# The second recurrence's masked blocks, multiplied in two tiles of 64 weight columns

**Trace summary.** One profiled execution on the slowest core, in us unless ns is written; L12 is line 12 of the kernel. 1 busy time (PEld: TensorE's weight loads), 2 busy tenths in 40 slices (PEclk: granted clock), 3 DMA queues, 4 the chain that ended last, 5 costly groups with the idle time before them and its releaser, 6 DMA issues.

```text
span 1364.8 us, 18673 instructions
## 1 busy us (share of the span) xinstructions
PE 1254.1 (92%) x7084; PEld 1076.4 (79%) x7084; DVE 482.8 (35%) x830; ACT 594.9 (44%) x878; POOL 905.2 (66%) x937
## 2 busy tenths in 40 slices
PE   3998999999999999998998888889888999999997
PEld 2897998898767888787988887667667977788775
DVE  6376335853354111103355552332234132211101
ACT  2463133324444544435443334444446444544533
POOL 0679334423376888785996665458788966688785
PEclk9999799999999999999999999899999999999999
DMA  8655113312364555554643423234545634455552
GB/s 321 189 156 139 47 52 103 93 32 78 93 216 154 173 186 186 174 191 125 177 149 108 121 96 124 77 123 132 184 162 147 194 124 139 154 185 185 186 179 99
DMA packets 182905, 196.34 MB, mean 144 GB/s; under 512 B 7416, under 2 KB 141856, under 8 KB 182688
## 3 DMA queue, kind: packets, MB, share of 16 engines
q1 hardware_dynamic: 178336, 186.37, 43.5%
q10 hardware_dynamic: 4480, 8.78, 2.0%
HBM read 194.06 MB, written 1.06 MB: 143 GB/s over the span
## 4 chain that ended last, share of the span: by engine, by line
PE 73%; DVE 9%; POOL 6%; ACT 5%; issue 5%; DMA 1%; POOLq 0%; ACTq 0%; DVEq 0%; SPq 0%
PE ps L617 19%; PE ps L619 18%; PE ps L618 18%; PE ps L614 16%; POOL wlo L2383 6%; PE ps L622 3%; DVE hE L1661 3%; DMA raw<-in_ada_w 1%; ACT hE L1148 1%; ACT whi L1148 1%; DVE acc L1669 1%; DVE gt L1661 1%; ACT L1148 1%; DVE x L1669 1%; DVE AD L2216 1%
## 5 line engine op out<-in xcount | busy, mean ns | idle before, releaser
L2383 POOL TENSOR_TENSOR wlo<-raw,whi 128x256 fp32r<-128x256 f32 (+1 forms) x904 | 893.9, 1020 | 371.0 <-ACT whi L1148 363.4
L1148 ACT ACTIVATE whi<-raw 128x1024 fp32r<-128x1024 f32 x325 | 341.5, 1056 | 314.6 <-PE ps L619 296.0
L617 PE MATMUL ps<-whi,hThi 128*128 128x512 f32 (+2 forms) x672 | 271.8, 404 | 9.7 <-POOL wlo L2383 4.3
L619 PE MATMUL ps<-whi,hTlo 128*128 128x512 f32 (+2 forms) x672 | 262.0, 390 | 0.0
L618 PE MATMUL ps<-wlo,hThi 128*128 128x512 f32 (+2 forms) x672 | 261.7, 389 | 0.0
L617 PE MATMUL ps<-hThi,whi 128*128 128x256 f32 x576 | 171.4, 298 | 9.7 <-POOL wlo L2383 4.1
L618 PE MATMUL ps<-hTlo,whi 128*128 128x256 f32 x576 | 165.8, 288 | 0.0
L619 PE MATMUL ps<-hThi,wlo 128*128 128x256 f32 x576 | 165.5, 287 | 0.0
L617 PEld LDWEIGHTS ps<-whi,hThi 128*128 128x128 f32 x672 | 129.5, 193 | 39.4 <-issue 13.7
L619 PEld LDWEIGHTS ps<-whi,hTlo 128*128 128x128 f32 x672 | 129.4, 193 | 27.0
L618 PEld LDWEIGHTS ps<-wlo,hThi 128*128 128x128 f32 x672 | 129.7, 193 | 22.5
(11 more groups left out here) (353 smaller groups left out, 1761.0 us busy)
## 6 DMA issues: line engine op xcount, KB each, us to landing
raw<-in_w_in SPq DMA_DIRECT2D x121, 512.0 KB, 3.6
raw<-in_ffn_w_in SPq DMA_DIRECT2D x176, 256.0 KB, 3.0
raw<-in_ffn_w_down SPq DMA_DIRECT2D x44, 512.0 KB, 3.5
raw<-in_ada_w SPq DMA_DIRECT2D x24, 512.0 KB, 5.3
raw<-in_w_mkv SPq DMA_DIRECT2D x16, 512.0 KB, 3.7
raw<-in_w_o SPq DMA_DIRECT2D x8, 512.0 KB, 3.6
raw<-in_w_branch_a SPq DMA_DIRECT2D x8, 512.0 KB, 3.5
raw<-in_w_branch_b SPq DMA_DIRECT2D x8, 512.0 KB, 3.5
```

The lines of the kernel that those rows point to most:

```text
L617: e.matmul(o, l[0], r[0], start=start, stop=False)
L619: return e.matmul(o, l[1], r[0], start=False, stop=stop)
L1148: return e.activation(o, i, f, **k)
L2383: p = e.tensor_tensor(wlo[c % NHL][:, o], raw[i % NRAW][:, o], whi[c % NHL][:, o], ALU.subtract)
```

**Timings so far.**

| | before |
|---|---|
| median of 3 executions | 1367.73 us (1364.2 to 1368.77) |
| the profiled execution | 1366.56 us, span 1364.8 us |
| TensorE matmuls busy | 1254.1 us, 92% |
| GpSimd busy | 905.2 us, 66% |
| ScalarE busy | 594.9 us, 44% |
| VectorE busy | 482.8 us, 35% |
| from 712 to 813 us: PE, VectorE, GpSimd busy | 89.61, 56.84, 67.28 us of 101.00 |

**Task.**

```python
bc = jnp.cumsum(to_chunks(logf), axis=3)
...
diff = bt[:, :, :, None, :] - bt[:, :, None, :, :]
decay = jnp.exp(jnp.where(mask, diff, -jnp.inf))
a = jnp.einsum('bhtd,bhsd,bhtsd->bhts', qt, kt, decay)
o_intra = jnp.einsum('bhts,bhsv->bhtv', a, it)
```

**Change tried.** In levels 0 to 5 each 128x64 product is made as two, of the weight columns 0 to 63 with the 32 moving columns of the same 64 tokens, and of the weight columns 64 to 127 with theirs. The results lie on the lower and the upper 64 partitions of 256 elements of the bank, and are written to AD by two masked copies of 64 partitions each. In level 6 only the valid product is made, 64 weight columns with 64 moving columns, and a plain copy of 64 partitions writes it. Level 7 is as before.

```diff
                             for t in range(2):
-                                s = slice(t * 128, t * 128 + 128)
-                                o = b[:, (2 * j + t) * 64:(2 * j + t) * 64 + 64].rearrange("p (a b) -> p a b", b=B)
-                                m = mm(o, hE[:, f0 + j, s], hE[:, f0 + j, s].rearrange("p (a c b) -> p a c b", c=2, b=B)[:, :, 1, :])
+                                if l == 6:
+                                    s = t * 128
+                                    m = mm(b[0:64, (2 * j + t) * 64:(2 * j + t) * 64 + 64], hE[:, f0 + j, s:s + 64],
+                                           hE[:, f0 + j, s + 64:s + 128])
+                                    continue
+
+                                for r in (0, 64):
+                                    s = slice(t * 128 + r, t * 128 + r + 64)
+                                    o = b[r:r + 64, (2 * j + t) * 32:(2 * j + t) * 32 + 32].rearrange("p (a b) -> p a b", b=B)
+                                    m = mm(o, hE[:, f0 + j, s], hE[:, f0 + j, s].rearrange("p (a c b) -> p a c b", c=2, b=B)[:, :, 1, :])
...
-                            m = C("off", 128 * l, 128).bitcast(U32).rearrange("p (a c b) -> p a c b", c=2, b=B)[:, :, 1, :]
-                            e.copy_predicated(o.rearrange("p j (a c b) -> p j a c b", c=2, b=B)[:, :, :, 1, :],
-                                              m.unsqueeze(1).broadcast_to([P, 8, 64 // B, B]),
-                                              b[:, :].rearrange("p (j a b) -> p j a b", j=8, b=B)).then_inc(s.tick(("AD", l, g)), 1)
+                            if l == 6:
+                                cp(o[0:64, :, 64:128], b[0:64, :].rearrange("p (j n) -> p j n", j=8)).then_inc(s.tick(("AD", l, g)), 1)
+                            for r in (slice(0, 64), slice(64, 128)) if l < 6 else ():
+                                m = C("off", 128 * l, 128)[r, r].bitcast(U32).rearrange("p (a c b) -> p a c b", c=2, b=B)[:, :, 1, :]
+                                e.copy_predicated(o[r, :, r].rearrange("p j (a c b) -> p j a c b", c=2, b=B)[:, :, :, 1, :],
+                                                  m.unsqueeze(1).broadcast_to([64, 8, 32 // B, B]),
+                                                  b[r, 0:256].rearrange("p (j a b) -> p j a b", j=8, b=B)).then_inc(
+                                    s.tick(("AD", l, g)), 1)
```

**Outcome.** The edit hardly moved the run time (-0.35%).

The changed kernel takes 1362.65 us (9 runs, 1357.55 to 1363.44) against 1367.16 us (9 runs, 1362.57 to 1371.05): ratio 0.9965, 95% interval 0.9951 to 0.9979. It is faster by 0.35%. The profiled executions have spans of 1359.6 and 1364.8 us.

A forecast was written before the change was run, and what follows sets the result against it. The serial chain building the second recurrence's blocks was taken to set the pace: 12 x (0.1 + 0.15) - 1.9 = +1.1 us, likeliest no measurable change, 1369 us, 8 times in 10 within 1362 to 1378.

The forecast's parts named there:

- what a narrow pair costs: Block products, levels 0 to 5: 0.116 us a pair less 0.058 for the narrower load; 32 pairs take 2.0 us, as before.
- way to faster: Block products: the two column halves work side by side, 0.5 us less in each of 12 rounds, 1363 us; chance 0.17.
- way to slower: Block products: a pair costs its issue, not below 0.085 us; a group takes 2.8 us, +9.5, 1377 us; slower 0.31.
- The moving columns: Block products: halving the moving columns was given no saving; only the narrower weight load took 58 ns off a pair.
- Level 6: 64-row level: the eight second tiles are not multiplied, about 0.95 us less in each of two groups, -1.9 us.
- The second copy: Masked copies on VectorE: two half copies take about 0.9 us against 0.741, some 0.15 more in each of 12 rounds.
- The pace of the stage: Second recurrence's block building, 712 to 813 us: the serial chain sets the pace, 6.55 us a round; additions show nearly in full.
- Emptying the array at the change of width: After each group of block products: a wait of 0.2 us or so, mostly falling into TensorE's 12.1 us of idle time.

**Why the prediction was wrong.**

The prediction was 1369 us and no measurable change; the changed kernel took 1362.65 us against 1367.16, 0.35% faster (ratio 0.9965, 0.9951 to 0.9979).

**The step that failed: what a narrow pair costs.** It took 58 ns off a pair of load and multiplication for the narrower load, which left 0.058 us a pair, and multiplied that by 32 pairs as if one followed the other: 2.0 us a group, as before. The trace shows 1.15 us, 0.030 us a pair. The 0.058 was right for one tile (the part of TensorE's array that 64 weight columns and their 64 output partitions take): with both halves put in the same tile of weight columns the loads follow at 0.058 us, a group takes 2.06 us, and the kernel is back at 1369.25 us, ratio 1.0016. In two tiles, on output partitions 0 to 63 and 64 to 127 in turn, the work of one goes on during that of the other. This is the main cause of the measured gain: 12 groups at 1.15 in place of 2.01 us. Two more, in the level of 64 rows, take 1.15 us as half of their work is left out. Over the 14 groups TensorE is free for other work 10.3 us earlier. The trace agrees with what the Trainium skill says in "TensorEngine Tiling (Array Packing)", section "Key Properties": different tiles can execute weight loads and matmuls in parallel. The prediction had this as its way to faster, at 0.5 us a round, where 0.86 was measured, and gave faster by over 0.3% a chance of 0.17. That this way's 1363 us is so near the measured time is luck: it priced the group too high and left out the waiting that took back more than half of the saving. Its way to slower, 0.085 us a pair for the issue alone, came from no measured row; the pairs took 0.030 and, in one tile, 0.058.

**The moving columns.** The prediction held that a pair costs its load, not its moving columns. That was right: with 64 moving columns in each of the two tiles in place of 32 a group takes 1.18 us, not 1.15, and the kernel 0.9968 of the time before. In one tile the loads follow at 0.058 us with 32 moving columns and at 0.059 with 64 (level 6, where all products lie in the lower tile). Splitting the moving columns was not needed for the gain.

**Level 6.** Leaving out the second tiles in the level of 64 rows saves 0.95 us in each of its two groups, it said; 2.01 to 1.15 us is 0.86. Done alone, without the split in the other levels, it changed no time that can be told from before (ratio 1.0002, 0.9978 to 1.0026).

**The second copy.** Two copies of half the size in place of one were to cost 0.15 us more a round; the two take 0.43 and 0.45 us against 0.73, which is 0.15. Right.

**The pace of the stage.** "What is added to the chain shows nearly in full" was only half right. It must hold for what is taken off as well, and of the 10.3 us that TensorE's groups save only 5.3 arrived in the stage, 113.5 to 108.2 us. TensorE's waits for VectorE rose by 6.1 us instead (10.8 to 16.9). The round that the prediction took as its measure, 6.55 us, was one of the shortest: the stage has 14 groups in 97.4 us from the first to the last, 7.5 us from one to the next. In the longer rounds two differences take 2.2 us and not 1.3, or the chain runs through matmuls of projections.

What made VectorE later are the second copies (1.7 us over the stage) and operations that the change doesn't touch: differences (26.6 to 29.0 us) and products with q (10.9 to 13.6 us). The products show it one by one. Five of them take 1.21 us in the changed kernel and the others 0.69 or less; before, none does. From 744.82 to 746.03 us one takes 1.21 us with GpSimd busy for all of it; at 766.03 us, with GpSimd busy for 0.30 of 0.68 us, it takes 0.68. With GpSimd's split of the weights in this stage cut to a small part, both kernels have 19.5 and 11.0 us in these groups, the waits don't rise with the change (7.9 and 7.5 us), and the times are 1354.65 and 1347.48 us, 7.2 apart. So it is shown that VectorE's slower operations, and with them most of the added waiting, come with GpSimd's work; how much is rough, as the granted clock of the stage differed too (1.00 and 0.97 in the two kernels with little GpSimd work, 0.95 and 0.97 with its full work). Why more of VectorE's time falls into GpSimd's bursts after the change is not: a shorter group shifts the rounds against the bursts, which is read from the traces and was not isolated.

The Trainium skill, "SBUF — State Buffer", section "Who interferes with whom", has it that a VectorE instruction with two SBUF inputs contends with a GpSimd instruction that reads SBUF. The trace agrees: the differences and the products with q have two inputs in SBUF and fall from 1.0 and 0.85 us in the mean to 0.69 when GpSimd has little to do. Not every such operation beside GpSimd gets longer, though: the product with k just ahead, from 744.17 us, takes 0.73 us with GpSimd busy too.

**Emptying the array at the change of width.** The wait was put at 0.2 us a group and into idle time. The weight loads around the first group show it (start us, us, what), before and after:

```profile
712.57 1.86 PEld L614 LDWEIGHTS ps<-hE 128*128 128x128 f32 x16 [1.71 <-DVE hE L1661]
714.35 0.19 PEld L617 LDWEIGHTS ps<-whi,hThi 128*128 128x128 f32 x1
```

```profile
709.93 1.01 PEld L614 LDWEIGHTS ps<-hE 128*64 128x64 f32 x32 [1.65 <-DVE hE L1668]
710.99 0.19 PEld L617 LDWEIGHTS ps<-whi,hThi 128*128 128x128 f32 x1
```

The group's last load starts at 712.57 + 1.86 - 0.19 = 714.24 us before and at 709.93 + 1.01 - 0.13 = 710.81 us after, and the next load 0.11 and 0.18 us behind it. So what the return to the full width adds is about 0.07 us, a third of the forecast, and some 1 us over 14 groups if it is the same at each. A longer gap between the first two matmuls of a projection is no sign of it: 0.22 us behind the changed kernel's group at 766.77 us, but 0.21 behind the group at 758.09 us of the kernel before, where the width doesn't change.

**What to carry to other kernels.**

Where weight loads set the pace of small matmuls (here 0.116 us a pair for 64 moving columns), split the weights in two tiles of 64 columns on the two halves of the output partitions and alternate them: the same multiplications take a little over half the time. Keep the moving data and the copy out as they are, if the wider result does no harm; that was as fast here. On a chain through VectorE don't count a saving in full while GpSimd works beside it: sum the unchanged operations, and TensorE's waits, in both traces. Here more than half of the groups' saving went that way.

**What the runs showed of the hardware beyond what was expected.**

- Weight loads for alternating column tiles, all with 128 rows, follow each other at 0.028 us, in the same tile at 0.058 us. Both are the same instructions but for the output's partitions.
- GpSimd's work costs some of VectorE's 128x512 operations with two SBUF inputs nearly twice their time: 0.69 us alone, 1.21 us in a burst. The masked copies from PSUM did not speed up without it: 12.7 us for 14 with GpSimd's full work, 12.6 without. Their long cases of 1.35 us (levels 0 and 1) are there in both.
- Little work for GpSimd took 14.6 us off the kernel before (1369.23 to 1354.65 us), of which the stage shows 7.5 (113.5 to 106.0). In the stage the granted clock was 1.00 in place of 0.95, and TensorE's waits are 2.9 us of the 7.5. Some of the cut work lay ahead of the stage, where GpSimd was busy for 416.1 in place of 435.6 us; the rest of the 14.6 was not followed.
